# SwiGLU gate and up blocks of two token tiles as seven half-depth products of operand sums

### Which function is being tuned?

```python
def swiglu_ffn(h, w_in, w_out):
    # w_in: (D, 2*D_FF) = [gate | up]; w_out: (D_FF, D)
    gate, up = jnp.split(h @ w_in, 2, axis=-1)
    return (jax.nn.silu(gate) * up) @ w_out

for i in range(DEPTH):
    mod = (cond @ ada_w[i] + ada_b[i]).reshape(bsz, N_SUB, N_MOD, D_MODEL)
    shift, scale, gate = mod[:, :, 0], mod[:, :, 1], mod[:, :, 2]
    h = modulate(rms_norm(x, norm_g[i, 0]), shift[:, 0], scale[:, 0])
    x = x + 0.5 * gate[:, 0, None, :] * swiglu_ffn(h, ffn_w_in[i, 0], ffn_w_out[i, 0])
    ...   # the mixer, in the same frame
    x = x + 0.5 * gate[:, 2, None, :] * swiglu_ffn(h, ffn_w_in[i, 1], ffn_w_out[i, 1])
return rms_norm(x, final_g)
```

### What does the change do?

For tiles 0 and 1 a block is a 2x2 matrix product: the tiles' inputs in two half depths of 8 chunks, against the gate and up weights in the same two halves. The change computes it with seven half-depth products instead of eight, in three banks. Four differences of weight quarters (`mix`, 128x1024 bf16 each) are made for each block on VectorE, for the next block behind the products of this one or in the last weight piece of an output group. Four combinations of the inputs (`sum`, 128x2816 bf16 each) are made once for each FFN; one of them overwrites the first half of tile 1's input. VectorE and ScalarE take intermediate sums out of the banks, two of them between products that go on into the same bank, and both gate products of the pair are on VectorE at the end of the block. Tile 2 is computed as before. Pairing begins at block 13 in the first FFN and at block 4 in the other three. AB has ten slots, so output groups follow the blocks more closely; the ring has four slots while the sums are held, and six otherwise. The last two blocks no longer run tile by tile.

```diff
+NSF = 4
+NAB = 10
 PIECE = 4096
 PACKET = 4096
 ACOL = 512
 NADA = 3
-GROUPS = [(0, 8), (8, 8), (16, 8), (24, 6), (30, 6), (36, 8)]
+NFC = FF // 128
+GROUPS = [(0, 8, 10), (8, 8, 18), (16, 8, 26), (24, 6, 34), (30, 6, 40), (36, 8, NFC)]
+GROUPS0 = [(0, 6, 12), (6, 6, 12), (12, 8, 22), (20, 8, 30), (28, 8, 38), (36, 8, NFC)]
...
+def first_paired(l, f):
+    return LENT + 1 if (l, f) == (0, 0) else 4
+
+
...
+def chunk_slot(l, f, fc):
+    return (fc - LENT) % NAB if (l, f) == (0, 0) and fc >= LENT else fc if (l, f) == (0, 0) else fc % NAB
+
+
...
-    def out_group(self, idx, spec_of, n, chunks):
+    def out_group(self, idx, spec_of, n, chunks, then=None):
         for dq in range(4):
             i = self.acquire(spec_of(dq))
             for d_ in range(4):
                 for ti in range(NT):
                     tok = self.out_unit(idx, i, n, 4 * dq + d_, ti, chunks)
+                    if then is not None and dq == 3 and 6 <= 3 * d_ + ti < 10:
+                        then(3 * d_ + ti - 6)
                     self.tick(n * 0.149, 0.0)
             self.release(i, tok)
...
-    def out_tilewise(self, idx, spec_of, n, chunks, start_norm, pre):
+    def out_tilewise(self, idx, spec_of, n, chunks, start_norm, pre=None):
         got = [self.acquire(spec_of(dq)) for dq in range(4)]
         self.ada_ready(idx + 1)
-        pre(0, None)
-        pre(1, None)
+        if pre is not None:
+            pre(0, None)
+            pre(1, None)
         for ti in range(NT):
             self.ada_hold = ti == NT - 1
-            if ti == 1:
+            if ti == 1 and pre is not None:
                 pre(2, lambda: self.next_norm(0, start_norm))
             for dc in range(KC):
                 tok = self.out_unit(idx, got[dc // 4], n, dc, ti, chunks)
-                if ti == 2 and dc == 0:
-                    self.next_norm(1, start_norm)
+                if dc == 0 and (ti == 2 or ti == 1 and pre is None):
+                    self.next_norm(ti - 1, start_norm)
                 self.stat(dc, ti)
                 self.flush_pe(2)
                 self.tick(n * 0.149, 1.0)
...
+    def sum_step(self, k, idx):
+        self.nsum += 1
+        self.emit("sum", k, self.nsum, self.h_at[idx, 1], [self.slot_gone[q] for q in (4, 5)] if k == 3 else [])
+        if k == 3:
+            assert not self.slot_held & {4, 5}
+            self.slot_held |= {4, 5}
+
+    def mix_step(self, k, i):
+        self.emit("mix", k, i, self.nblock, self.piece_landed(i) if k == 0 else None)
+
+    def paired(self, sl, i, first, after):
+        n = self.nblock
+        self.nblock += 1
+        za, zb, zc = self.bank(0), self.bank(1), self.bank(2)
+        self.inside = []
+        self.emit("pair_mm", za, zb, zc, i, n, self.nsum - 4 if first else None, self.piece_wait(i))
+        self.emit("pair_a", za, zb, n)
+        self.emit("pair_u", zb, n)
+        self.tick(3.0)
+        self.emit("pair_w", zb, n)
+        self.emit("pair_c22", zc, n)
+        self.tick(1.5)
+        self.emit("pair_s1", za, n)
+        self.emit("pair_c21", zb, n)
+        self.emit("pair_s2", zb, n)
+        self.emit("pair_c12", zc, n)
+        self.emit("pair_out", za, zc, sl, n)
+        for ti in range(2):
+            self.ab_at[sl, ti] = (len(self.steps), ("pair_m%d" % (ti + 1), n + 1), "dve")
+        wanted, self.inside = self.inside, None
+        self.flush_late(0 if wanted else None)
+        for k in range(4 if after else 0):
+            after(k)
+        self.tick(3.8)
+        return ("full2", zc[1] + 1)
+
...
         rate = 1.25 if idx == 0 else 0.85
+        st0 = first_paired(l, f)
+        groups = groups_of(l, f)
+        piece = {}
+
+        def in_piece(fc):
+            if fc not in piece:
+                piece[fc] = self.acquire(("fin", l, f, fc))
+            return piece[fc]
 
         def in_unit(fc, ti, i, mid=None):
-            za, zu = self.zpair()
+            za, zu = self.zpair() if fc < st0 else (self.bank(3), self.ynext())
             self.mm16(idx, i, 0, ti, za)
             if mid is not None:
                 mid()
             self.tick(2.4, rate)
             self.mm16(idx, i, 1, ti, zu)
             tb, gone = self.tnext()
-            sl = fc % 16
+            sl = chunk_slot(l, f, fc)
             self.emit("glu", za, zu, tb, gone, sl, ti)
             tok = ("free%d" % zu[0], zu[1] + 1)
             self.tf_gone[tb] = tok
-            self.ab_at[sl, ti] = (len(self.steps), tok)
+            self.ab_at[sl, ti] = (len(self.steps), tok, "dve")
             self.tick(2.4, rate)
             return ("full%d" % zu[0], zu[1] + 1)
 
-        nfc = 0
-        NFC = FF // 128
-
-        def in_fc(fc):
+        def mix(k):
+            self.mix_step(k, in_piece(nxt[0]))
+        nxt = [st0]
+
+        def in_fc(fc, last):
             if fc == LENT and idx == 0:
                 self.ada_until(lambda: self.ada_done(0, 0, 11))
             if fc == 0:
-                got = [self.acquire(("fin", l, f, q)) for q in range(4)]
+                got = [in_piece(q) for q in range(4)]
                 for ti in range(NT):
                     for q in range(4):
                         tok = in_unit(q, ti, got[q], mid=self.enter_sub if ti == 0 and q == 0 else None)
                         if ti == NT - 1:
                             self.release(got[q], tok)
+                        if st0 == 4:
+                            if (ti, q) in ((1, 2), (1, 3), (2, 0), (2, 1)):
+                                self.sum_step(4 * ti + q - 6, idx)
+                            if ti == 2 and q >= 2:
+                                mix(2 * q - 4)
+                                mix(2 * q - 3)
                     if ti == 1:
                         self.ada_hold = False
                 return 4
-            i = self.acquire(("fin", l, f, fc))
+            i = in_piece(fc)
+            if fc >= st0:
+                nxt[0] = fc + 1
+                done = self.paired(chunk_slot(l, f, fc), i, fc == st0, None if last else mix)
+                if fc == NFC - 1:
+                    self.slot_gone[4] = self.slot_gone[5] = done
+                    self.slot_held -= {4, 5}
+                    self.pump()
+                self.release(i, in_unit(fc, 2, i))
+                return fc + 1
             for ti in range(NT):
                 tok = in_unit(fc, ti, i)
+                if fc == st0 - 1:
+                    for k in ((0, 1), (2, 3), ())[ti]:
+                        self.sum_step(k, idx)
+                    for k in ((), (0, 1), (2, 3))[ti]:
+                        mix(k)
             self.release(i, tok)
             return fc + 1
 
-        for g, (f0, n) in enumerate(GROUPS):
-            while nfc < min(NFC - TWIN, f0 + 16):
-                nfc = in_fc(nfc)
+        nfc = 0
+        for g, (f0, n, upto) in enumerate(groups):
+            while nfc < upto:
+                nfc = in_fc(nfc, nfc == upto - 1)
             if g == 0:
                 self.ada_until(lambda: self.ada_done(l, s, 11))
-            chunks = [(f0 + j) % 16 for j in range(n)]
+            chunks = [chunk_slot(l, f, f0 + j) for j in range(n)]
             spec_of = lambda dq, g=g: ("fout", l, f, g, dq)
-            if g < len(GROUPS) - 1:
-                self.out_group(idx, spec_of, n, chunks)
+            if g < len(groups) - 1:
+                self.out_group(idx, spec_of, n, chunks, mix if nfc > st0 else None)
             else:
-                gin = [self.acquire(("fin", l, f, NFC - TWIN + j)) for j in range(TWIN)]
-
-                def pre(ti, mid):
-                    for j in range(TWIN):
-                        tok = in_unit(NFC - TWIN + j, ti, gin[j], mid=mid if j == 0 else None)
-                        if ti == NT - 1:
-                            self.release(gin[j], tok)
-                self.out_tilewise(idx, spec_of, n, chunks, on_next, pre)
+                self.out_tilewise(idx, spec_of, n, chunks, on_next)
 
 
     def spill(self, ti, kc):
...
+def six_slots(spec):
+
+    if spec[0] == "fin":
+        return spec[3] < (9 if spec[1:3] == (0, 0) else 4)
+    return spec[0] != "fout" or spec[3] == len(GROUPS) - 1 and spec[4] > 1
+
+
+def piece_slots():
+
+    free, times, out = list(range(NS)), [0] * NS, []
+    for spec in PIECES:
+        k = next(k for k in free if k < NSF or six_slots(spec))
+        free.remove(k)
+        free.append(k)
+        times[k] += 1
+        out.append((k, times[k]))
+    return out
+
+
+SLOT = piece_slots()
...
+    half = 8 * TN
+    SUM0 = AB0 + NAB * T
+    MIX0 = SUM0 + 3 * half
+    cur[0] = MIX0 + 6 * 1024
+    ring += [carve(PIECE, at=AB0 + 16 * T + i * PIECE) for i in range(NS - NSF)]
+    assert AB0 + 16 * T + (NS - NSF) * PIECE <= cur[0]
+    sums = [carve(half, at=SUM0 + i * half).rearrange("p (c t) -> p c t", c=8) for i in range(3)]
+    sums.insert(2, hb[:, 0:8, TN:2 * TN])
+    mixed = [carve(1024, at=MIX0 + i * 1024).rearrange("p (c m) -> p c m", c=8) for i in range(6)]
...
```

(188 more changed lines are left out.)

17 lines of the change are left out of this document (10 added, 7 removed).

### What does the profiler show before the change?

One profiled execution on the slowest core, in us unless ns is written; L12 is line 12 of the kernel. 1 busy time (PEld: TensorE's weight loads), 2 busy tenths in 40 slices (PEclk: granted clock), 3 DMA queues, 4 the chain that ended last, 5 costly groups with the idle time before them and its releaser, 6 DMA issues.

```text
span 5063.7 us, 86315 instructions; the slowest of 8 cores (5043.1 to 5063.7 us)
## 1 busy us (share of the span) xinstructions
PE 4692.2 (93%) x31988; PEld 3055.3 (60%) x31988; DVE 2235.4 (44%) x3789; ACT 920.0 (18%) x1840; POOL 641.8 (13%) x750
## 2 busy tenths in 40 slices
PE   0598999998999999999999999999896799999998
PEld 0265666664556666666666666665574466666665
DVE  7344455564455354555634554534425311221245
ACT  1410100015305101000141001003335430000002
POOL 0100000004003000000040000002633130000000
PEclk9899999999999999999999999999997899999999
DMA  9697777767485877777667777643658554444342
GB/s 280 143 189 154 172 176 174 168 155 146 71 195 110 177 172 174 175 174 167 155 127 182 175 179 171 165 73 80 139 98 143 114 92 75 76 76 73 65 80 86
DMA packets 438137, 708.36 MB, mean 140 GB/s; under 512 B 86752, under 2 KB 128608, under 8 KB 437344
## 3 DMA queue, kind: packets, MB, share of 16 engines
q0 software_dynamic: 171424, 335.66, 39.9%
q1 hardware_dynamic: 266304, 367.18, 24.2%
HBM read 1006.66 MB, written 31.72 MB: 205 GB/s over the span
## 4 chain that ended last, share of the span: by engine, by line
PE 83%; DMA 6%; DVE 4%; issue 2%; ACT 2%; SPq 2%; POOL 1%; DVEq 0%; ACTq 0%; POOLq 0%
PE bank L1172 52%; PE bank L1186 25%; DMA SB<-adaw 3%; PE bank L1224 2%; DVE SB L1440 2%; PE bank L1282 2%; PE bank L1256 1%; DMA SB<-xT 1%; PE bank L1196 1%; POOL SB L1651 1%; SPq L1763 1%; DMA yphase<-SB 1%; DMA SB<-wstream 1%; ACT SB L1312 1%; DMA hphase<-SB 1%
## 5 line engine op out<-in xcount | busy, mean ns | idle before, releaser
L1172 PE MATMUL bank<-SB 128*128 128x352 bf16 x19200 | 2903.7, 314 | 29.2 <-ACT SB L1312 11.4
L1172 PEld LDWEIGHTS bank<-SB 128*128 128x128 bf16 x19200 | 1880.0, 98 | 1020.7 <-issue 32.2
L1186 PE MATMUL bank<-SB 128*128 128x352 bf16 x9216 | 1427.7, 314 | 18.9 <-DVE SB L1505 18.3
L1186 PEld LDWEIGHTS bank<-SB 128*128 128x128 bf16 x9216 | 901.9, 98 | 499.1 <-issue 24.2
L1440 DVE SCALAR_TENSOR_TENSOR SB<-SB 128x512 f32<-128x512 f32 x1080 | 815.8, 755 | 378.4 <-DMA SB<-adaw 348.5
L1505 DVE SCALAR_TENSOR_TENSOR SB<-bank,SB 128x352 f32<-128x352 f32 x1248 | 721.3, 582 | 405.5 <-PE bank L1186 395.8
L1489 DVE TENSOR_TENSOR SB<-SB,bank 128x352 bf16<-128x352 f32 x528 | 274.8, 520 | 1366.6 <-PE bank L1172 1342.5
L1642 POOL DMA_DIRECT2D SB<-wstream x324 | 243.9, 753 | 3603.1 <-PE bank L1172 2297.6
L1326 ACT ACTIVATE SB<-bank 128x352 f32<-128x352 f32 x528 | 244.2, 463 | 2509.3 <-PE bank L1172 2496.1
L1651 POOL TENSOR_TENSOR SB<-SB 128x352 f32<-128x352 f32 x264 | 249.8, 960 | 526.4 <-DVE SB L1469 416.3
L1299 ACT ACTIVATE SB<-SB 128x352 bf16<-128x352 f32 x336 | 161.1, 492 | 252.6 <-DVE SB L1505 172.1
(11 more groups left out here) (80 smaller groups left out, 1075.3 us busy)
## 6 DMA issues: line engine op xcount, KB each, us to landing
SB<-wstream POOLq DMA_DIRECT2D x295, 1024.0 KB, 10.2
SB<-adaw SPq DMA_DIRECT2D x1152, 256.0 KB, 4.9
SB<-wstream POOLq DMA_DIRECT2D x32, 768.0 KB, 7.9
xspill<-SB SPq DMA_DIRECT2D x20, 704.0 KB, 7.9
SB<-xspill SPq DMA_DIRECT2D x20, 704.0 KB, 7.4
SB<-xT SPq DMA_DIRECT2D x3, 2816.0 KB, 24.4
outT<-SB SPq DMA_DIRECT2D x12, 704.0 KB, 3.3
SB<-hphase SPq DMA_DIRECT2D x48, 88.0 KB, 3.2
```

The source lines that it names most:

```text
L1172: ins = e.matmul(bank[z[0]][:, 0:TN], lhsT=pc[:, kc * 256 + half * 128:kc * 256 + half * 128 + 128], rhs=hb[:, kc, ts_[ti]], start=(kc == ...
L1186: ins = e.matmul(bank[y[0]][:, 0:TN], lhsT=pc[:, j * 512 + dcl * 128:j * 512 + dcl * 128 + 128], rhs=AB[:, chunks[j], ts_[ti]], start=(j = ...
```

### How long did it take before?

| | |
|---|---|
| median of 3 runs | 5069.95 us (5067.08 to 5752.31) |
| span of the profiled execution, slowest core | 5063.7 us (cores: 5043.1 to 5063.7) |
| granted TensorE clock, mean of the slowest core | 0.978 |
| TensorE busy | 4692.2 us, 93% |
| VectorE busy | 2235.4 us, 44% |
| ScalarE, GpSimd busy | 920.0 us, 641.8 us |
| chain that ended last: TensorE | 83% |
| of it gate and up matmuls (L1172), output groups (L1186) | 52%, 25% |

### What happened to the run time?

The edit cost 2.5% of the run time.

| | before | after |
|---|---|---|
| median of 4 runs | 5068.51 us | 5208.1 us (5179.97 to 5620.43) |
| ratio, 95% interval | | 1.0254 [1.0214, 1.0294] |
| span of the profiled execution, slowest core | 5063.7 us | 5178.4 us |
| TensorE busy, matmuls | 4692.2 us, 31988 | 4592.2 us, 30780 |
| VectorE busy | 2235.4 us | 2980.1 us |

The change made the kernel 2.5% slower, though TensorE has 1208 matmuls fewer.

A forecast was written before the change was run, and what follows sets the result against it. TensorE was taken to bound the kernel where the change acts: 5070 us, less 180 for matmuls, plus 26 for in-block waits and twice 15 around them, gave 4946, stated as 4945 us. The range was 4885 to 5015 us.

The forecast's parts named there:

- The saving: TensorE, 151 paired blocks of the four FFNs: 8 matmuls fewer in each, 1208 in all, 180 us less.
- The size of a weight difference: VectorE, each paired block: one difference of 1024 bf16 elements takes 0.68 us, the four 2.7 us.
- room for the work: VectorE, each paired block with modulation steps: 11.2 us of work fits beside 88 matmuls that last 13.1 us.
- the waits inside the blocks: TensorE, about 105 blocks that still have modulation steps: 0.25 us of waits each, 26 us, and none later.
- 7.8 us of queued work: VectorE queue, from a block's last product to the next block's first sum: about 7.8 us against 8.2 us of matmuls.
- the slow side: Differences near 1.5 us and load waits make each of 105 blocks wait about 3 us: 5235 us; chance of slower 0.05.
- 30 for everything around them: Differences in output groups' last weight piece, some 15 us; first operand sums and the last group, another 15 us.
- The sum: Whole kernel: 5070 - 180 + 26 + 15 + 15 = 4946, given as 4945 us.

### Why was the prediction wrong?

I forecast 4945 us and a gain of 2.4%; the kernel took 5208.1 us against 5068.51, a ratio of 1.0254 [1.0214, 1.0294].

**The main cause.** In every block the change makes TensorE wait for sums that VectorE takes out of a bank between products (`pair_u`, the first, and `pair_w`, the second). These stand in VectorE's one in-order queue, and that queue also holds the background modulation steps, which wait for their own loads from three buffers. With all but the first 192 of those steps reading data that is always in SBUF (the loads still running, the steps 496 columns wide instead of 512, the modulation reduced to its bias) and everything else as in the change, the kernel took 4924 us (ratio to the kernel before 0.9719 [0.9624, 0.9814]) and TensorE's wait for the second sum was 3.9 us instead of 126.2 us. By the two ratios the load waits account for (1.0254 - 0.9719) x 5068 = 271 us, with some 50 us of uncertainty either way; the profiled spans differ by 269.5 us, of which 193 us are idle time of TensorE and 76 us busy time of the same 30780 matmuls.

**What was right.** The saving: 1208 matmuls, 180 us. The last FFN, which has no modulation steps, went from 956.7 to 910.5 us, where 320 matmuls of 0.149 us are 47.7 us; with pairing in that FFN alone a single execution took 5019.64 us against 5066.23. The size of a weight difference: 0.68 us forecast, 686 ns measured. That VectorE has room for the work: it was busy for 64% of an FFN stretch with modulation. The Trainium skill, page "VectorE: DVE Perf Modes", section "The perf-mode tier table (the rule you actually need)", has a bf16 tensor_tensor between SBUF tiles at twice the rate of an f32 one; the trace agrees, 686 ns for 1024 bf16 elements against 519 ns for 352 in f32.

**The step that failed.** I put the waits inside the blocks at 0.25 us in each of 105 blocks, 26 us in all. I had got there by adding up busy time: 7.8 us of queued work against 8.2 us of matmuls ahead of the first sum (56 matmuls of 0.149 us, so 8.3). Three things were wrong with that.

- The queue's time is not its busy time. The page before showed modulation steps standing 348.5 us for their loads, and I used such waits only for the slow side. Before, TensorE stood no more than 0.2 us for VectorE between 1700 and 2300 us, so that time was free. With one more wait for the steps put into the kernel before, and no work added, TensorE stood 42.4 us for them and the kernel took 1.0097 [1.0074, 1.0120] of its time.
- I added up the queue ahead of the first sum, which cost 8.6 us, and did no such working for the second, which cost 126.2 us. On average 1.32 modulation steps stood between the two in the second FFN, and VectorE stood 1.48 us per block for their data.
- The differences lengthen those waits. Four of them (2.69 us) hold back the three modulation steps behind them, which empty all three buffers, so the next loads are issued late. With differences of 16 columns instead of 1024, which take 0.70 us for the four (nearly all of the weight differences left out), the three steps still ran together but earlier, the load waits between the two sums fell to 0.07 us a block, TensorE's wait for the second sum to 14.9 us, and the time to 4994 us (0.9852 [0.9761, 0.9943]). The loads also landed faster there, 4.8 us after their issue instead of 5.7. So neither the loads nor the differences do it alone: taking away the one gives 271 us back, the other (1.0254 - 0.9852) x 5068 = 204 us.

In the three FFNs with modulation TensorE's idle time grew by 34.7, 84.2 and 67.6 us, 187 in all, where I had 26 for the blocks and 30 for everything around them.

**The clock, which I had left out.** The sum had no term for it. In FFN 2, the second of the four, the granted clock was at full speed throughout before; after, it was at its lower level, 1.2 GHz, for 71.7 us. Over the first three FFNs and the gMLP such stretches grew from 102.4 to 266.2 us; at half speed they do half the work, so they cost about 82 us more, an estimate. The busy time agrees with it: 888 matmuls fewer are 132 us at 0.149 us each, and TensorE's busy time in these stages fell by only 50 us. With the gMLP the idle time grew by 213 us; 213 + 82 - 180 = 115 us, and the two profiled spans differ by 114.7 us. From the trace, a wait of 4.54 us and the clock around it (granted share in the third column from the right):

```profile
1733.00:1737.00 4.00, 4.00 (x29) 2.64 (x27) 2.13 (x6) 0.33 (x1) 0.02 (x1) 1.00 1.07 225
1737.00:1741.00 4.00, 0.49 (x4) 0.10 (x1) 1.05 (x2) 0.46 (x1) 0.00 (x0) 1.00 1.09 256
1741.00:1745.00 4.00, 2.97 (x11) 1.54 (x12) 1.76 (x4) 0.00 (x0) 0.00 (x0) 0.57 0.49 161
1745.00:1749.00 4.00, 4.00 (x29) 2.61 (x28) 2.91 (x7) 0.96 (x2) 0.00 (x0) 1.00 0.00 0
```

TensorE stands still, and just when it has work again it runs 11 matmuls in 2.97 us. From 1660 to 2300 us each of the six longest waits (3.23 to 11.20 us) had such a stretch, beginning in the wait or within 1 us of its end, and the others (3.10 us and less) had none. The length of the wait alone does not settle it: in FFN 3 four waits of 2.1 to 2.6 us had one too. With the load waits gone FFN 2 and 3 had 6.8 us of it together. The Trainium skill, page "TensorE: Matmul & The Clock Gate", section "HAM oscillation — how this bites in real kernels", warns of idle gaps between matmuls for this reason; the trace agrees, with 0.57 after a 4.54 us gap.

**A small term with a new cause.** The gMLP grew by 27.1 us. 24.5 us of it is one wait: the modulation of the next stage was not complete, and TensorE stood while VectorE ran the missing steps one after the other, each behind its load. With pairing in the last FFN alone the wait there was 1.0 us, as before, so the pairing of the first FFN brings it; with the steps' data resident 13.9 us of it stayed, so it is not the loads alone. In the kernel's program steps are ordered per microsecond of TensorE work (one in 2.6), and the change orders 13.1 us a block instead of 14.4. That this is why steps were missing is read from the program and the trace, not from a run of its own.

**What stays open.** By its ratio the run with resident data took 38 us more than the kernel before less 180 us, which is inside its interval of 48 us; by the profiled spans it is 25 us. There TensorE stood 22 us more than before: 19.4 us more for missing modulation steps (134.4 against 115.0), 12.2 us for the two sums, and 9.7 us less in the output groups (8.6 against 18.3 before, and 45.1 with real loads). The rest was not taken apart. More load buffers, the plain cure, were not tried: the kernel's SBUF allocation had 32 of its 106416 bf16 elements a partition left, and a buffer takes 1024.

### What carries over to other kernels?

Before you make the bottleneck engine wait for an operation on a helper engine, list everything that stands ahead of it in that engine's queue, with the waits and not only the durations: idle time on the helper that was free becomes time on the path. If work in the background waits for loads and has few buffers, work put ahead of it delays the next loads, and the delay turns up as load waits further down the queue. Moving such steps out of the way in one block is not a cure: with the same steps all behind the differences TensorE waited 303.6 us for the first sum instead of 126.2 us for the second, and the kernel took 5422 us. And price waits of several microseconds on TensorE above their length, because its clock can fall at them: here some 82 us on top of 213 us.

### What did the runs show of the hardware?

- Waits of TensorE can cost more than they last, but not all of them do: in the first three FFNs and the gMLP 213 us of added idle time came with 164 us more at half clock, while the 42.4 us of waits, of 4.4 us at most, that were put into the kernel before left FFN 2 and 3 with 10.2 us of it instead of 3.4.
- A bf16 tensor_tensor of 128x1024 took 686 ns on VectorE, the 128x2816 operand sums 1619 ns, and four of 128x16 together 0.70 us: a difference of 1.6% of the columns takes a quarter of the time, so small operations there are not nearly free.
